# Three rounded passes for retention updates and inner outputs, a new order in the last norm, and an earlier start of the front's loads and scale

## The diff under test

Updates `U` and inner outputs `O` for the prompt take rounded operands in three passes; VectorE and ScalarE compute the high and low parts of scores, decayed keys and values, and a value accumulator is released after VectorE has its low part instead of after ScalarE's copy. At the front the identity is loaded apart from the other constants, the memory tokens come by column quarters on the queue of the weights, their squares are taken earlier and the scale after the seventh group instead of the eighth. In the last norm the scaling of a tile comes behind the next tile's adds and squares. Buffers and semaphores that this needs are left out of the diff below.

```diff
@@ -446,10 +450,20 @@
         sgs = c.take(CW)
         c = Carve(R2)
         qkT, STm = c.take(4, SEQ + NS), c.take(5, P)
-        kdec, rstate, Wst = c.take(2, RK), c.take(2, RV), c.take(4, 2, RV)
+        rstate, Wst = c.take(2, RV), c.take(4, 2, RV)
         qz, kr, kq = c.take(2, DEC_B, HB), c.take(2, RK), c.take(2, RK)
         c.at = 5 * D
         mt, zm, rdec = c.take(GK, SEQ + NS), c.take(DEC_B, NS), c.take(P + NS)
+        score = c.take(P)
+
+        V_hi = R1r[:, 5 * CW:9 * CW].rearrange("p (t n) -> p t n", n=CW)
+        V_lo = R1r[:, 15 * CW:19 * CW].rearrange("p (t n) -> p t n", n=CW)
+        c = Carve(R2r, c.at)
+        S_lo, kdec = c.take(NT, P), c.take(2, RK)
+        at = 4 * (SEQ + NS)
+        S_hi = R2r[:, at:at + NT * P].rearrange("p (t n) -> p t n", n=P)
+        c = Carve(R2r, at + 5 * P + 2 * RV + 8 * RV + 2 * DEC_B * HB + 4 * RK)
+        kdec_lo = c.take(2, RK)
 
         kzb = split[:, 0:2 * RK].rearrange("p (s n) -> p s n", s=2)
         Vx = split[:, 2 * RK:].rearrange("p (g n) -> p g n", g=2)
...
@@ -555,8 +570,11 @@
             for l in range(2):
                 for n, w in enumerate((I.w_xk, I.w_xv)):
                     for g in range(GPC):
-                        if l == 0 and n == 0 and g == 2:
-                            sp.wait_ge(mem_in, 32)
+                        if l == 0 and n == 0 and g < 3:
+                            for q in ((0,), (1,), (2, 3))[g]:
+                                for m in range(2):
+                                    src = I.mem_prompt[0, m * P:(m + 1) * P, CW * q:CW * (q + 1)]
+                                    sp.dma_start(memX[:, m, CW * q:CW * (q + 1)], src).then_inc(mem_in[q], 16)
                         group(Lin(plan.groups["mem"] + GPC * (2 * l + n)), g, w[l], GK * g, 0)
             base = plan.groups["even"]
             w = I.w_in_even[0]
...
@@ -749,12 +767,13 @@
                 elif n == NT and g % 2 == 0:
                     split_ready(stage, ("s", g // 2))
 
-            pe.wait_ge(consts_in, 16)
+            pe.wait_ge(ident_in, 16)
             pe.wait_ge(gains_in, 16)
             pe.wait_ge(*is_free("mem", "gains"))
             tp(bank_of("mem", "gains")[:, 0:GM], grow, GM).then_inc(FULL("mem", "gains"), 1)
-            pe.wait_ge(mem_in, 32)
             for n in range(3):
+                if n % 2 == 0:
+                    pe.wait_ge(mem_in[n // 2], 32)
                 xt_half("mem", n, memX, n)
 
             def mem_step(ch, step):
...
@@ -769,6 +788,9 @@
                                 wait_apart()
                         xt_half("n0", (1, g - 1), X[:, 2:4], g - 1)
                 elif ch == 0 and g + 3 < GPC:
+                    if g % 2:
+                        pe.wait_ge(mem_in[(g + 3) // 2], 32)
+                        wait_apart()
                     xt_half("mem", g + 3, memX, g + 3)
                 elif ch == 0 and g == GPC - 1:
                     pe.wait_ge(xgains_in, 32)
...
@@ -1250,7 +1272,9 @@
                     c = int(name[1])
                     pe.wait_ge(*is_drained(stage, ("B", c), i))
 
-                    mm = pe.matmul(bk[:, :], STm[:, c], V[:, c], start=True, stop=(c == 0))
+                    pe.matmul(bk[:, :], S_hi[:, c], V_hi[:, c], start=True, stop=False)
+                    pe.matmul(bk[:, :], S_hi[:, c], V_lo[:, c], start=False, stop=False)
+                    mm = pe.matmul(bk[:, :], S_lo[:, c], V_hi[:, c], start=False, stop=(c == 0))
                     if c:
                         pe.wait_ge(*is_drained(stage, f"U{c - 1}1", i))
                         for k in range(2):
...
@@ -1258,7 +1282,10 @@
                 elif kind == "U":
                     c, m = int(name[1]), int(name[2])
                     pe.wait_ge(kdec_ready, 4 * h + (c + 1))
-                    mm = pe.matmul(bk[:, :], kdec[:, c % 2, m * P:(m + 1) * P], V[:, c], start=True, stop=True)
+                    hi, lo = (k[:, c % 2, m * P:(m + 1) * P] for k in (kdec, kdec_lo))
+                    pe.matmul(bk[:, :], hi, V_hi[:, c], start=True, stop=False)
+                    pe.matmul(bk[:, :], hi, V_lo[:, c], start=False, stop=False)
+                    mm = pe.matmul(bk[:, :], lo, V_hi[:, c], start=False, stop=True)
                 else:
                     half, q = int(name[1]), int(name[2])
                     pe.wait_ge(gated, 5 * h + 10 + (2 * q + 2 if q < 2 else 5))
...
@@ -1439,10 +1466,9 @@
                 act.dma_start(X[0:NS, NT], src).then_inc(x_in, 16)
 
 
-            act.dma_start(cst[:, :], consts).then_inc(consts_in, 16)
+            act.dma_start(cst[:, 0:P], consts[:, 0:P]).then_inc(ident_in, 16)
             act.dma_start(grow, I.norm_mem.rearrange("l (k p) -> (l k) p", p=P)).then_inc(gains_in, 16)
-            for m in range(2):
-                act.dma_start(memX[:, m], I.mem_prompt[0, m * P:(m + 1) * P, :]).then_inc(mem_in, 16)
+            act.dma_start(cst[:, P:NCONST], consts[:, P:NCONST]).then_inc(consts_in, 16)
             for n, g in enumerate((I.norm_mix, I.norm_cross)):
                 act.dma_start(xgrow[GM * n:GM * (n + 1), :], g.rearrange("l (k p) -> (l k) p", p=P)).then_inc(xgains_in, 16)
             hi(Lin(0), 0)
...
@@ -1480,9 +1506,12 @@
                 if ch == 0:
                     if g + 3 < GPC:
                         hi_half("mem", g + 3, g + 3, 0, "norm_mem0")
-                    if g in (1, 3):
-                        squares(memX, [g // 2], wide)
-                    if g == 6:
+                    if g == 1:
+                        for q in range(4):
+                            act.wait_ge(mem_in[q], 32)
+                    if g in (1, 2):
+                        squares(memX, [g - 1], wide)
+                    if g == 4:
                         sqrt(plan.st["mem"], 2)
                 elif ch == 1:
                     if g == 0:
...
@@ -1857,7 +1886,7 @@
                 for t in range(NT):
                     act.wait_ge(*is_full(stage, ("B", t), i))
                     bk = bank_of(stage, ("B", t))
-                    copy(V[:, t], bk[:, :], scale=scale_of(t)).then_inc(FREE(stage, ("B", t)), 1)
+                    copy(V_hi[:, t], bk[:, :], scale=scale_of(t)).then_inc(v_hi, 1)
 
             def load_state(h, b):
                 src = I.state_ret[0].rearrange("b h (k p) e -> b h p k e", p=P)[ORD[b], h]
...
@@ -1998,6 +2027,13 @@
                 chunk(Lin(base + 4 * GPC + GPC * i), between=(lambda steps: rout_steps(i, steps)) if i else None)
                 chunk_squares("rout", "acc", i + 4, i)
             cross(1)
+            def finish(j):
+                t = LAST[j]
+                r = rows(t)
+                rstd(6 + j)
+                act.wait_ge(y_gain, NT + 1 + t + 1)
+                copy(xg[0:r, t, 0:D // 2], xg[0:r, t, 0:D // 2], scale=scale_of(t)).then_inc(y_act, 1)
+
             for j, t in enumerate(LAST):
                 r = rows(t)
                 for n in (2, 3):
...
@@ -2005,11 +2041,11 @@
                     act.activation(junk[0:r, :], X[0:r, t, CW * n:CW * (n + 1)], ACT.Square, accum_out=sq[0:r, t, n:n + 1])\
                         .then_inc(squares_done, 1)
                     act.drain()
+                if j:
+                    finish(j - 1)
                 act.wait_ge(var_ready, plan.st["fin"] + j + 1)
                 act.activation(stat[0:r, 16 + t:17 + t], stat[0:r, 8 + t:9 + t], ACT.Sqrt).then_inc(std_ready, 1)
-                rstd(6 + j)
-                act.wait_ge(y_gain, NT + 1 + t + 1)
-                copy(xg[0:r, t, 0:D // 2], xg[0:r, t, 0:D // 2], scale=scale_of(t)).then_inc(y_act, 1)
+            finish(NT)
 
 
         @block.vector
...
@@ -2114,7 +2150,8 @@
             do(v.memset(wsTs, 0.0).then_inc(ws_zeroed, 1))
             for g in range(GPC):
                 lo_half("mem", g, g, 0, "norm_mem0")
-            rms_scales(plan.st["mem"], 2, 2, 85)
+                if g == 6:
+                    rms_scales(plan.st["mem"], 2, 2, 85)
             for g in range(GPC):
                 lo_half("mem", GPC + g, g, 256, "norm_mem1")
             for g in range(GPC):
...
@@ -2498,7 +2536,12 @@
                     v.wait_ge(*is_full(stage, name, i))
                     bk = bank_of(stage, name)
                     dec = rdec[:, 0:P] if c < NT else rdec[0:NS, P:P + NS]
-                    do(v.tensor_tensor(STm[0:r, c, 0:r], bk[0:r, 0:r], dec, ALU.mult).then_inc(FREE(stage, name), 1))
+                    if c < NT:
+                        do(v.tensor_tensor(score, bk[:, 0:P], dec, ALU.mult))
+                        do(v.tensor_scalar(S_hi[:, c], score, 1.0, None, ALU.mult))
+                        do(v.tensor_tensor(S_lo[:, c], score, S_hi[:, c].bitcast(F32), ALU.subtract).then_inc(FREE(stage, name), 1))
+                    else:
+                        do(v.tensor_tensor(STm[0:r, c, 0:r], bk[0:r, 0:r], dec, ALU.mult).then_inc(FREE(stage, name), 1))
                 elif name == "T4":
                     v.wait_ge(*is_drained(stage, name, i))
```

(50 more changed lines are left out.)

## What the kernel has to compute

```python
def retention_chunk(state, q, k, v, log_g):       # one chunk of 128 rows, per head
    decay = jnp.where(rel[None] >= 0, jnp.exp(jnp.maximum(rel, 0.0)[None] * log_g[:, None, None]), 0.0)
    scores = jnp.einsum('bthd,bshd->bhts', q, k) * decay[None]
    inner = jnp.einsum('bhts,bshe->bthe', scores, v)
    cross = jnp.einsum('bthd,bhde->bthe', q * q_decay[None, :, :, None], state)
    new_state = jnp.exp(t * log_g)[None, :, None, None] * state \
        + jnp.einsum('bshd,bshe->bhde', k * k_decay[None, :, :, None], v)
    return new_state, inner + cross

def memory_kv(mem, g_mem, w_k, w_v):              # the front of the kernel
    h = rmsnorm(mem, g_mem)
    return (h @ w_k).reshape(bsz, m, X_HEADS, X_HEAD_DIM), (h @ w_v).reshape(bsz, m, X_HEADS, X_HEAD_DIM)

y = x32 * lax.rsqrt(jnp.mean(x32 * x32, axis=-1, keepdims=True) + EPS) * g    # rmsnorm; the last one closes the kernel
```

## Baseline

| | before |
|---|---|
| median of 3 runs | 3213.77 us (3211.83 to 3214.22) |
| profiled execution, its own time | 3213.55 us |
| span in its profile | 3211.7 us |
| TensorE matmul busy | 3165.1 us, 99% of the span |
| VectorE, ScalarE, GpSimd busy | 1011.3, 994.2, 1070.4 us |
| L1261, state updates | 128 records, 66.0 us busy |
| L1253, inner outputs | 64 records, 32.6 us busy |

### Profiler output for the unedited kernel

The page is one execution under the profiler, slowest core; times in us unless marked ns, Lnnn a source line. Parts: engine busy times, 40 slices in busy tenths (PEclk is TensorE's granted clock), DMA queues, the critical chain, the costliest instruction groups (busy, mean ns, idle before and its releaser), DMA issues.

```text
span 3211.7 us, 41256 instructions
## 1 busy us (share of the span) xinstructions
PE 3165.1 (99%) x14931; PEld 2498.0 (78%) x14931; DVE 1011.3 (31%) x1767; ACT 994.2 (31%) x1515; POOL 1070.4 (33%) x454
## 2 busy tenths in 40 slices
PE   8999999999999999999999999999999999999997
PEld 6887777777888787777868777786877778888876
DVE  2302254333113523324132332413233251130335
ACT  5623343333223431222213122221312231122343
POOL 6632323232333132332323233232333323333322
PEclk9999999999999999999999999999999999999999
DMA  7523222223223343334344333434433363332233
GB/s 259 151 81 102 69 72 66 67 73 122 77 79 118 119 166 120 107 108 144 115 129 137 118 106 108 144 115 136 129 118 106 118 230 120 102 122 79 79 126 124
DMA packets 211008, 374.26 MB, mean 117 GB/s; under 512 B 20400, under 2 KB 59280, under 8 KB 207568
## 3 DMA queue, kind: packets, MB, share of 16 engines
q1 hardware_dynamic: 137744, 233.34, 23.4%
q10 hardware_dynamic: 73104, 138.57, 12.9%
HBM read 312.68 MB, written 60.16 MB: 116 GB/s over the span
## 4 chain that ended last, share of the span: by engine, by line
issue 73%; POOL 25%; POOLq 1%; DVE 0%; ACT 0%; DVEq 0%; ACTq 0%
POOL w_lo L621 25%; POOL R L628 0%; POOLq L620 0%; POOLq L618 0%; DVE R L2644 0%; DVE R L2636 0%; POOLq L350 0%; ACT R L2005 0%; POOLq L621 0%; DVEq L2019 0%; ACT R L1340 0%; ACTq L2007 0%; ACT stat L2009 0%; DVE stat L2640 0%; DVE stat L2024 0%
## 5 line engine op out<-in xcount | busy, mean ns | idle before, releaser
L621 POOL TENSOR_TENSOR w_lo<-w_raw,w_hi 128x1024 fp32r<-128x1024 f32 x440 | 1056.7, 2403 | 2113.7 <-ACT w_hi L1328 2113.3
L651 PE MATMUL bank<-w_hi,xT_hi 128*128 128x512 f32 (+1 forms) x2688 | 1096.9, 408 | 3.7 <-ACT R L1340 3.2
L653 PE MATMUL bank<-w_hi,xT_lo 128*128 128x512 f32 (+1 forms) x2688 | 1045.8, 389 | 0.0
L652 PE MATMUL bank<-w_lo,xT_hi 128*128 128x512 f32 (+1 forms) x2688 | 1042.5, 388 | 0.0
L1328 ACT ACTIVATE w_hi<-w_raw 128x1024 fp32r<-128x1024 f32 x440 | 466.1, 1060 | 1365.0 <-PE bank L656 1251.3
L651 PEld LDWEIGHTS bank<-w_hi,xT_hi 128*128 128x128 f32 x2688 | 506.4, 188 | 137.1 <-issue 42.6
L652 PEld LDWEIGHTS bank<-w_lo,xT_hi 128*128 128x128 f32 x2688 | 506.6, 188 | 106.3 <-issue 13.4
L653 PEld LDWEIGHTS bank<-w_hi,xT_lo 128*128 128x128 f32 x2688 | 505.3, 188 | 107.8
L655 PE MATMUL bank<-w_hi,xT_sample 128*128 128x512 f32 (+1 forms) x768 | 309.5, 403 | 0.0
L656 PE MATMUL bank<-w_lo,xT_sample 128*128 128x512 f32 (+1 forms) x768 | 297.6, 388 | 0.0
L1340 ACT ACTIVATE R<-bank 128x512 f32<-128x512 f32 (+5 forms) x230 | 115.0, 505 | 346.0 <-PE bank L693 270.4
(11 more groups left out here) (224 smaller groups left out, 2483.4 us busy)
## 6 DMA issues: line engine op xcount, KB each, us to landing
w_raw<-in_w_in_ret SPq DMA_DIRECT2D x128, 512.0 KB, 3.7
w_raw<-in_w_in_even SPq DMA_DIRECT2D x80, 512.0 KB, 3.6
w_raw<-in_w_in_ret SPq DMA_DIRECT2D x128, 256.0 KB, 2.9
R<-in_state_ret ACTq DMA_DIRECT2D x64, 512.0 KB, 5.4
out_ret_state_sample<-R ACTq DMA_DIRECT2D x64, 512.0 KB, 3.2
w_raw<-in_w_out_ret SPq DMA_DIRECT2D x64, 512.0 KB, 3.6
w_raw<-in_w_out_even SPq DMA_DIRECT2D x32, 512.0 KB, 3.6
mix_scratch<-R ACTq DMA_DIRECT2D x16, 576.0 KB, 3.8
```

The source lines that it names most:

```text
L621: pool.tensor_tensor(wlo[:, s], raw[:, s], whi[:, s].bitcast(F32), ALU.subtract).then_inc(lo_ready, 1)
L651: pe.matmul(acc, th[:, k, tok], hi[:, kk, 0:width], start=first, stop=False)
L652: pe.matmul(acc, th[:, k, tok], lo[:, kk, 0:width], start=False, stop=False)
L653: mm = pe.matmul(acc, tl[:, k, tok], hi[:, kk, 0:width], start=False, stop=last)
```

## Expected

TensorE, busy for 99% of the span, was taken to bound the kernel except in the closing norm. Retention 15, front 10 and last norm 5 make 30 us, less 1 us for new waits: 3184 us, range 3175 to 3193.

## Measured

New time over old: 0.9942, so faster.

The changed kernel takes 3193.59 us (median of 4 runs, 3190.24 to 3195.66) against 3212.8 us of the kernel before (median of 4): ratio 0.9942, 95% interval [0.9931, 0.9954], 19.2 us or 0.6% faster. That lies 0.6 us outside the forecast range and 9.6 us above the forecast. The profiled execution is one of the faster ones: 3190.24 us, span 3188.5 us.

The account below looks back on a forecast made before the run.

Parts of the forecast that it names:

- Retention: 64 updates and 32 inner outputs: three rounded passes for each float32 product save about 0.16 us, 15 us in all.
- 1 for new waits: Head of each gate chunk, where inner sample output closely follows the sample's values: small new waits cost 1 us.
- the extra work of VectorE: Retention: VectorE computes the remainders, about 5.6 us per head, thought to fit in slack.
- Last norm: Closing norm: 5.5 us per tile is a chain through VectorE and ScalarE; overlapping them gains 5 us.
- VectorE's own work: Last norm: about 4.5 us per tile remains on VectorE once the engines overlap.
- Front: Kernel start: earlier memory tokens, no first eviction wait and no slow stretch behind it, together 10 us.
- the earlier memory tokens: Front: a quarter ahead of the first weights removes 5 us of TensorE's 5.91 us wait for the whole.
- TensorE's wait for the first chunk's eviction: Front: this wait of 2.99 us goes with the earlier scale.
- the slow stretch behind that wait: Front: matmul records of 0.63 us until 48.8 us go with the earlier scale, worth another 2.5 us.
- The rival of the forecast: Retention: VectorE's 5.6 us per head all exposed, 45 us over eight heads, about 3229 us; chance of slower 0.03.

## Afterwards

### Why the forecast missed: the changed front gives back what it gains

The main cause of the measured 19.2 us is the retention, about 13 us, and the last norm, about 5 us; the front, for which the forecast counted 10 us, gives nothing that the medians show. With the front changed alone the kernel took 3212.47 us against 3211.74, ratio 1.0002 [0.9993, 1.0011]; with the front alone put back the changed kernel took 3192.9 us, as fast as the full change with its 3193.59.

- **Retention, forecast 15 us, less 1 for new waits: right.** Three rounded passes hold TensorE for 0.70 us where a float32 product held it for 0.85; 96 products make 14.4. The stretch from the first to the last sample-state update took 1373.0 and 1372.7 us with float32 products and 1358.2 to 1360.6 with the passes, 13.2 us less by the means. The rest of about 1 us fits the small new waits ahead of the score products, 1.4 us in all in the changed kernel and not there before; the execution with 1358.2 us has none of them. The forecast had placed its 1 us at the sample outputs of the gate chunks, where no such wait came, so that size was right by luck. But for these waits the extra work of VectorE stays in slack.
- **Last norm, forecast 5 us: right.** From the last projection matmul's start to the end the kernels take 13.5 to 14.3 us instead of 18.6 to 18.8; a tile's period is 4.62 us instead of 5.51, close to the 4.5 us that the forecast counted for VectorE's own work.
- **Front, forecast 10 us: this is the step that failed.** It counted 5 us for the earlier memory tokens, 2.99 for TensorE's wait for the first chunk's eviction, which needs the scale, and 2.5 for the slow stretch behind that wait. The second and third went; the first was mis-sized, and a new wait was overlooked.
  - The start: projections begin 3.35 us earlier (11.93 instead of 15.28), but the first ones at half pace, until about 17 us. By the fifth set of interleaved transposes 1.0 us of the lead is left (28.55 against 29.53). With the gaps ahead of them filled by transposes the matmuls ran at full pace at once and that set came 2.1 us earlier still. The granted clock shows 1.00 in the slow stretch, but the trace's first clock record stands only at 17.1 us, its end; the starts, 0.43 us apart as where the clock shows 0.50 (1.2 GHz), tell the pace.
  - The Trainium skill, page "TensorE: Matmul & The Clock Gate", Part 1, calls half speed the array's default when idle; the 0.43 us spacing after an idle start agrees.
  - The waits: the eviction wait went, but a new one came. The forecast did not see that VectorE now computes the scale ahead of the eighth low half (`xT_lo`, the remainder of the memory tokens that go with the eighth weight group), and that TensorE needs this low half to end the first chunk. The scale's operations on 128x2 numbers take 0.16 us alone and 2.2 to 2.3 us when they fall beside GpSimd's 2.4 us subtractions. Two of them were held for a whole subtraction in the changed kernel (wait 2.47 us, no slow stretch), three with the front alone (wait 4.95 us, then a granted clock of 0.50 for some 6 us). The second case uses up the whole gain.
  - The rule for it is in the Trainium skill, page "SBUF — State Buffer", "Who interferes with whom": of a VectorE and a GpSimd instruction that both need the port pair they share, the first to issue has it for its whole length, and the other is blocked. The 2.2 to 2.3 us here agree.
  - What shows it is one statement: with the scale computed behind the eighth low half, as before, and all else changed, the wait is gone, the low half begins at 30.24 us instead of 37.42, and the kernel takes 3189.94 us, ratio 0.993 [0.9917, 0.9944]: 3.7 us better than the full change, in overlapping intervals.
  - The front by itself: behind it every kernel has a wait of TensorE of 1.76 us, which ended at 257.23 us before, at 257.24 with the front alone changed, at 252.93 in the full change and at 249.52 and 250.38 with the scale behind the eighth low half. In these executions the front thus gave nothing, 4.3, 7.7 and 6.9 us of its 10. The parts of the 4.3 come to 4.0: 1.0 of lead, 2.99 and 2.5 for the old wait and its slow stretch, less 2.47 for the new wait.
- **The spread.** The changed kernel's four runs fall in two pairs, near 3191 and near 3195.6 us, and the profiled execution is of the lower pair: its trace shows 23.2 us of gain, 4 us more than the medians. Two held operations against three would make such a step. That this is what sets the pairs apart was not shown, since no execution of the other pair was traced; with the scale behind, all six runs stay within 3186.68 to 3191.12 us.
- **The rival of the forecast,** that VectorE's extra work per head would be exposed (3229 us), did not come: the new waits ahead of the score products sum to at most 1.8 us in any traced kernel with the three passes.

The price of moving the scale could be read in the trace before; VectorE's timeline there:

```profile
37.36 1.82 DVE L2025 TENSOR_TENSOR stat<-stat 128x2 f32<-128x2 f32 x1
39.26 2.24 DVE L2026 SCALAR_TENSOR_TENSOR stat<-stat 128x2 f32<-128x2 f32 x1
```

At 0.16 us each these two would have ended the scale 3.7 us earlier (an estimate from these rows), and the old eviction wait was 2.99 us. On this estimate held operations account for that wait too, and the change moved them in front of the low half.

Open stays what the front with the scale behind the eighth low half is worth on average, by the medians 3 to 4 us and in the two traces 6.9 and 7.7, since kernels of the same front differ by nearly that much ahead of the retention (1254.2 and 1251.5 us, both with the old front). Of these 2.7 us 1.5 lie in the front: the slow stretch behind the eviction wait ended near 49 us in the one and near 46 us in the other, and the 1.76 us wait at 257.23 and 255.74.

### What to carry to other kernels

Before a statement is moved earlier on an in-order engine, list what now stands behind it and who waits for that: here a scale that nobody needed yet was put ahead of an operand that TensorE was about to need. A chain of tiny VectorE operations beside a busy GpSimd is to be priced at the GpSimd instruction that it can meet, not at its time alone: of the six operations here two or three took as long as one. An earlier start is worth what the engine's pace at that point makes of it: count when a later landmark is reached, not when the first instruction starts.

### What the runs showed of the hardware

With thirteen transposes added at the head of TensorE's program, far from the retention's loop, the one execution taken shows six waits of 2.6 to 3.1 us on TensorE's own instructions and half-pace stretches behind them: from the first to the last state update 1383.7 us instead of 1360.4. The waits stand 189 us apart, from 1377.17 to 2324.14 us, as often as the loop of seven turns jumps back; the full change shows waits for its own instructions of 0.2 to 0.8 us near the same place in five turns. The Trainium skill, page "Runtime: NRT & Kernel Launch", "Instruction fetch mechanics", says that instructions come in fixed blocks and that a taken branch to a block outside the current window stalls; a shift of the loop against the blocks would fit, but no run here shows it. Whatever the cause, the 27 us that this kernel lost lie for the most part in a stage that the edit does not touch, so the effect of an edit is read from the stage it touches and not from the total.
